# Keys, values and gates of all prompt tokens summed slice by slice with the tokens moving, in an 8-core decoder-layer kernel

## The chip, the cores and the metric

One Trainium2 chip, eight cores, each with its own program data and no traffic between them. The time is device microseconds of the slowest core, from its first instruction to its last; the span of a profiled core is the same thing seen by the hardware profiler, a little shorter. Engines are called PE (matmul), ACT, DVE, POOL, and SP for the queue that issues the weight loads.

## The reference, cut

```
xn = rmsnorm(x, n1g);  z = xn @ w_in                  # x: 512 prompt tokens, 8 x 8 sample tokens, D = 2048
bg, cg, xt, q, k, v, o, ig, fg = split(z)             # 3 x 1024, 4x128, 4x128, 4x256, 4x256, 4, 4
y_conv = rmsnorm(bg * conv3(cg * xt), conv_g)
h, C, n, m = mlstm(q, k, v, ig + b_i, logsigmoid(fg + b_f))   # decayed scores q.k over all earlier tokens, times v
x = x + concat(y_conv, sigmoid(o) * rmsnorm(h)) @ w_out
x = x + (silu(hn @ wg) * (hn @ wu)) @ wd;  hn = rmsnorm(x, n2g)      # FF = 5632
y = rmsnorm(x, final_g)
```

All in float32. It also returns the convolution tails and the memories C, n, m.

## The kernel before

Each core owns 64 prompt tokens and 8 sample tokens, 72 rows, and two halo rows for the convolution. It needs the other prompt tokens only for the scores and the value sums. All weights stream past each core in 400 pieces of 512 KB (two slices of 128 input rows by 512 columns). A list `STREAM` of (chunk, piece) gives their order: q, c0, x0, b0, kt, c1, x1, b1, o0, k, v0, v1, o1 (8 pieces each), then out0 to out3, then g and u of eleven FFN column blocks, then four down chunks of 22. SP issues the loads in that order; each waits (L351) until its place in SBUF is free. The places are dealt by hand-written keys: 8 from the start, some more as early tiles die, and 13 that open when the last head transpose `th1` is done.

float32 accuracy is had from three reduced-precision products. ACT rounds a piece to `whi` (L719), DVE subtracts to `wlo` (L966), and PE runs `hi*whi`, `lo*whi`, `hi*wlo` (L420 to L422) for each slice, the 72 rows as the stationary operand and 512 weight columns moving. There are only four `whi` places until late, so the split of a piece waits until the piece four ahead of it is used. ACT and DVE run in order; calls of `ahead(n)`, written into their programs, split all pieces up to n. `LAST[c] + LOOK` is four pieces beyond chunk c.

PE's first part, by order: transposes of normalised tokens into `xnT` (L456); per 128 tokens one full float32 product for the first head's keys, half its values and the gates (`own_kvg`, L393 with `kvg`), set between chunks; q; c0; x0; b0; then q is multiplied with the transposed key weights `kt` into `qk` (L529), so that scores come straight from `xnT` (`score`, L393 with `qk`, four of 64 products); mask sums (L543); c1, x1, b1; the denominators; eight `mix_tokens` (L393 with `sm`, `xr`), which weight the tokens by the scores; o0 and k between them; then v0, v1 applied to the mixed tokens `ymhi`, `ymlo`; s8, csum, num8, o1, and the head transposes th0, th1 (L444) inside out0. PSUM has four banks for numbered `USES` (bank is number mod 4) and four "wide" ones. A use opens only when the previous one in its bank has been read.

After x0 comes `tu0`, the transpose of `ut`, which DVE forms in `conv_in` after `ahead(LAST["x0"] + LOOK)`. In the order before, PE runs two `own_kvg` pieces and the sample gates between x0 and `tu0`, and scores 2 and 3 between x1 and `tu1`.

Of the kernel before, what the change touches and what calls it, by code (L numbers as in the profile page):

```python
# [20 lines left out]
ALU = mybir.AluOpType  # L21
# [5 lines left out]
P = 128  # L27
# [24 lines left out]
QW = 96  # L52
QPAD = H * T + QW - T

# [25 lines left out]
STREAM = [(c, j) for c in CHUNKS for j in range(pieces_of(c))]  # L80
# [4 lines left out]
SPLIT = [n for n, (c, _) in enumerate(STREAM) if c != "kt"]  # L85
SPLIT_OF = {n: i for i, n in enumerate(SPLIT)}
HI = 4
LOOK = 4
AHEAD = 6


USES = ["q", "c0", "tq", "x0", "gates8", "tu0", "b0", "tb0", "arow", "rel8", "c1", "spread0", "spread1", "acol", "x1",
        "tu1", "b1", "den", "tb1", "o0", "k", "memory", "tk", "v0", "v1", "v2", "v3", "s8", "csum"]
USES += ["o1", "th0", "th1"]
# [3 lines left out]
USES += [f"tf{FCH - 1}"] + [f"down{n}" for n in range(CH)]  # L98
USE = {x: n for n, x in enumerate(USES)}


X_ORDER = (ST - 1, ST, 0, 1, 2)
QJ = KT // 4
turn_banks = lambda ts: [(t, j) for t in ts for j in range(4 if t < ST else 1)]
OWN_TURNS, TURNS = len(turn_banks(X_ORDER[:2])), len(turn_banks(X_ORDER))
KVG_ORDER = (ST - 1, 0, 1, 2)
WIDE = turn_banks(X_ORDER[:2]) + [("kvg", ST - 1)] + turn_banks(X_ORDER[2:4]) + [("kvg", 0)] + turn_banks(X_ORDER[4:])
WIDE += [("kvg", t) for t in KVG_ORDER[2:]] + [("qk", h, j) for h in range(H) for j in range(QJ)]
WIDE += [("score", t) for t in range(ST)] + [("mixx", j) for j in range(KT // 2)]
MIXED = len(WIDE)  # L110
MIX_THIRDS = (0, 1, 2), (3, 4, 5), (6, 7)
# [5 lines left out]
def released(n):  # L117

    chunk, j = STREAM[n]
    if chunk == "kt":  # L120
        return "wide", WIDE_AT["qk", j // 2, 2 * (j % 2) + 1] + 1
    if n == LAST[chunk]:
        return "use", USE[{"v0": "v1", "v1": "v3"}.get(chunk, chunk)] + 1
    return "piece", sum(1 for m in range(n + 1) if STREAM[m][0] != "kt" and m != LAST[STREAM[m][0]])


def trunk(nc):
# [6 lines left out]
    w_kvg = dram("w_kvg", [P, KT * KVG])  # L134
# [8 lines left out]
    with ExitStack() as ctx:  # L143
# [13 lines left out]
        xr = place("xr", [P, ST, D])  # L157
        X1_0 = late[0]
        x1, yg = place("x1", [T, D], late), place("yg", [T, D], late)
        GF0 = late[0]  # L160
        gf = place("gf", [T, D], late)
        xo = nc.alloc_sbuf_tensor_at("xo", [T, D], F32, offset=base + GF0 - 4 * D)
        sg, hc = place("sg", [T, 2, N], late), place("hc", [T, 2, N], late)
        assert late[0] <= top[0]

        mix_at, hid_at = [top[0]], [top[0]]
        XT0 = top[0]
        xnT = place("xnT", [P, KT, SLOTS])
        XT1 = top[0]
# [5 lines left out]
        assert max(mix_at[0], xn2f_at[0]) <= top[0]  # L175

        A0 = top[0]
        kvg_at, qk_at, mixed_at = [A0], [A0], [A0]
        kvg, qk = place("kvg", [P, KT, KVG], kvg_at), place("qk", [P, KT, H, TL], qk_at)
        MASKS0 = max(kvg_at[0], qk_at[0])  # L180
        junk_at, masks_at = [MASKS0], [MASKS0]
        junk = place("junk", [P, D], junk_at)
        suffix, after = (place(n, [P, ST, SEQ], masks_at, F32R) for n in ("suffix", "after"))
        ymhi, ymlo = (place(n, [P, KT, H, T], mixed_at, F32R) for n in ("ymhi", "ymlo"))
        top[0] = max(masks_at[0], mixed_at[0])

        XS0 = top[0]
        early_at, heads_at = [top[0]], [top[0]]
        SD0 = top[0]
        sd, sw, sm = (place(n, [P, ST, H, TL]) for n in ("sd", "sw", "sm"))  # L190
        xs, index = place("xs", [TS, D], early_at), place("index_s", [P, 2, SEQ], early_at)
        hb, so = place("hb", [T, H, DV], heads_at), place("so", [T, H, DV], heads_at)
        vaug = place("vaug", [T, H, DV + 1], heads_at)
        top[0] = max(top[0], heads_at[0])
        A1 = top[0]
# [6 lines left out]
        ss, rs = place("ss", [P, ST + 1]), place("rs", [P, ST + 1])  # L202
# [9 lines left out]
        qT, kT, qa = place("qT", [P, QPAD]), place("kT", [P, H, T]), place("qa", [P, H, T])  # L212
        kv0 = place("kv0", [P, ST, 2 * P + 1])
        zc, ut, bt = place("zc", [TH, N]), place("ut", [TH, N]), place("bt", [TH, N])
        u, cv = place("u", [P, NG, UW]), place("cv", [P, PER, CW])
        yc, sq = place("yc", [P, NG, T]), place("sq", [P, NG, T])
        G = [P, ST + 1, H]
# [8 lines left out]
        spread = place("spread", [P, H, RW])  # L226
        nm_new, wk, kw = place("nm_new", [P, 1]), place("wk", [P, ST]), place("kw", [P, ST, P])
# [26 lines left out]
        places = [(n - R1, j, [], always) for j, n in enumerate(range(R1))]  # L254

        for start, end, highs, key, told, until in (
                (XS0, XS0 + 4 * D, 0, SLOT_OF["q", 0], [("wide", OWN_TURNS)], LAST["b0"]),
                (MASKS0, masks_at[0], 0, LAST["kt"], [("use", USE["rel8"] + 1)], LAST["b1"]),  # L260
                (SD0, SD0 + PIECE, 0, LAST["c1"] + 1, [("sw", 1)], LAST["v0"]),
                (SD0 + PIECE, SD0 + 2 * PIECE, 0, LAST["x1"], [("sm", ST)], LAST["o0"]),
                (XT0, XT1, 0, LAST["x1"], [("wide", WIDE_AT["score", ST - 1] + 1)], None),
                (X1_0, X1_0 + 4 * D, 0, LAST["k"], [("wide", MIXED)], LAST["out0"]),
                (GF0, late[0], 0, LAST["k"], [("wide", MIXED)], LAST["g0"]),
                (A0, mixed_at[0], 4, LAST["v1"], [("use", USE["v3"] + 1)], always),
                (mixed_at[0], A1, 0, LAST["o1"] + 2, [("use", USE["th1"] + 1)], always),
                (M0, M1, 0, LAST["o1"] + 2, [("use", USE["th1"] + 1)], always)):
            for i, off in enumerate(range(start, end - PIECE + 1, PIECE)):
                if start == XT0:  # L270
                    until = LAST["v1" if off < mix_at[0] else "o1" if off + PIECE > hid_at[0] else f"out{CH - 1}"]
# [19 lines left out]
        hi_at, hi_before = deal(SPLIT, hi_places)  # L291
        hi_of = {n: his[j] for n, j in hi_at.items()}
        load_no, loads = [], {}
        for j in at_of.values():
            loads[j] = loads.get(j, 0) + 1
            load_no.append(loads[j])
# [7 lines left out]
        bank = lambda use: ps[:, USE[use] % 4, :]  # L304
# [4 lines left out]
        x_in = [sem(f"x_in{t}") for t in range(ST + 1)]  # L309
# [33 lines left out]
        def _(sp):  # L343
# [5 lines left out]
            def load_weights(n):  # L349
                for what, count in before[n]:  # L350
                    sp.wait_ge(counter[what], count)  # L351
# [1167 lines left out]
```

## Time and profile before

| | us |
|---|---|
| median of 3 runs | 826.83 |
| lowest and highest run | 776.86, 843.58 |
| the profiled execution, its own time | 777.26 |
| its span on core 3 (slowest; the others 770.1 to 774.9) | 775.7 |
| PE busy, DVE busy, ACT busy | 701.1, 572.3, 467.7 |
| mean granted clock of PE over the cores | 0.972 to 0.978 |

Busy PE is 90% of the span, but PE is not the limit everywhere: a piece is 512 KB for the transfers and six products for PE, and which of the two is slower differs by stage. The table of the slices, the waits of the load queue and the order of time have to be read together.

### The profile page before, as it was taken

Reading aid. Unit: us, or ns where it says so; the run is one execution under the profiler, and the core shown is the slowest. Engines: PE = TensorE matmul, PEld = TensorE weight load, DVE = VectorE, ACT = ScalarE, POOL = GpSimd, SP = SyncE. Lnnn points to the kernel's source line nnn. Section 1 sums busy time; section 2 is a strip of 40 time slices with the busy share of each in tenths; the row PEclk is TensorE's granted clock in tenths of the full one; section 3 lists DMA queues with packets and bytes.
Section 4 is the critical chain, followed back from the end, with each engine's and each line's share of the span. In section 5 each row is a group of like instructions: output and inputs, shape, how many; then the busy total and the mean of one; then the engine's idle time right before and its main releaser. Section 6 shows DMA issues by size and latency. Waiting matters only on the chain.

```text
span 775.7 us, 11490 instructions; the slowest of 8 cores (770.1 to 775.7 us)
## 1 busy us (share of the span) xinstructions
PE 701.1 (90%) x3276; PEld 465.7 (60%) x3276; DVE 572.3 (74%) x671; ACT 467.7 (60%) x524; POOL 2.5 (0%) x13
## 2 busy tenths in 40 slices
PE   0878999999999988799799999999899879998984
PEld 0746777687677985466466666665555445665652
DVE  1557755745865687788799988888888859878784
ACT  2354542523456566576887877766677648667674
POOL 0000000000010000000000000000000000000000
PEclk9998999999999999899999999999999989999998
DMA  8981767675794798899999999999999999999991
GB/s 264 344 293 29 230 203 240 216 257 183 216 300 152 223 333 296 273 318 342 322 342 314 339 336 323 341 325 335 325 339 332 334 339 317 340 320 343 326 334 51
DMA packets 59917, 220.85 MB, mean 285 GB/s; under 512 B 6938, under 2 KB 7066, under 8 KB 59066
## 3 DMA queue, kind: packets, MB, share of 16 engines
q1 hardware_dynamic: 58840, 217.93, 85.4%
q10 hardware_dynamic: 1018, 2.19, 0.9%
q8 instruction: 29, 0.48, 0.2%
q14 instruction: 30, 0.25, 0.1%
HBM read 218.90 MB, written 1.20 MB: 284 GB/s over the span
## 4 chain that ended last, share of the span: by engine, by line
PE 59%; SPq 14%; DMA 12%; DVE 6%; issue 4%; ACT 3%; ACTq 0%; DVEq 0%
PE ps L420 14%; SPq L353 14%; PE ps L422 14%; PE ps L421 14%; PE ps L393 13%; DMA raw<-w_ffn 7%; DMA raw<-w_down 3%; DVE wlo L966 2%; DMA vecs_s<-vecs 2%; PE ps L529 2%; ACT whi L719 1%; DVE xnT L1019 1%; ACT junk L742 1%; PE ps L444 0%; PE ps L543 0%
## 5 line engine op out<-in xcount | busy, mean ns | idle before, releaser
L966 DVE TENSOR_TENSOR wlo<-raw,whi 128x1024 fp32r<-128x1024 f32 x392 | 464.5, 1222 | 79.1 <-ACT whi L719 72.4
L719 ACT ACTIVATE whi<-raw 128x1024 fp32r<-128x1024 f32 x392 | 404.3, 1057 | 150.9 <-PE ps L422 76.7
L420 PE MATMUL ps<-whi,xn2hi 128*72 128x512 f32 x352 | 140.2, 398 | 12.7 <-DVE wlo L966 12.3
L422 PE MATMUL ps<-wlo,xn2hi 128*72 128x512 f32 x352 | 139.2, 396 | 0.0
L421 PE MATMUL ps<-whi,xn2lo 128*72 128x512 f32 x352 | 138.8, 394 | 0.0
L420 PE MATMUL ps<-whi,hhi 128*72 128x512 f32 x176 | 71.1, 404 | 11.0 <-DVE wlo L966 11.0
L420 PEld LDWEIGHTS ps<-whi,xn2hi 128*72 128x72 f32 x352 | 50.0, 142 | 50.4 <-issue 22.0
L420 PE MATMUL ps<-whi,xohi 128*72 128x512 f32 (+1 forms) x160 | 64.9, 406 | 7.9 <-DVE wlo L966 7.9
L421 PE MATMUL ps<-whi,hlo 128*72 128x512 f32 x176 | 71.1, 404 | 0.0
L422 PE MATMUL ps<-wlo,hhi 128*72 128x512 f32 x176 | 70.9, 403 | 0.0
L422 PEld LDWEIGHTS ps<-wlo,xn2hi 128*72 128x72 f32 x352 | 50.0, 142 | 31.9 <-issue 0.6
L421 PEld LDWEIGHTS ps<-whi,xn2lo 128*72 128x72 f32 x352 | 50.1, 142 | 28.9 <-issue 0.6
L422 PE MATMUL ps<-wlo,xohi 128*72 128x512 f32 (+1 forms) x160 | 63.6, 398 | 0.0
L421 PE MATMUL ps<-whi,xolo 128*72 128x512 f32 (+1 forms) x160 | 63.4, 396 | 0.0
L420 PEld LDWEIGHTS ps<-whi,hhi 128*72 128x72 f32 x176 | 25.6, 145 | 29.9 <-issue 15.5
L393 PE MATMUL ps<-kvg,xnT 128*128 128x264 f32 (+1 forms) x160 | 36.5, 390 | 3.9 <-DVEq L1023 2.3
L420 PEld LDWEIGHTS ps<-whi,xohi 128*72 128x72 f32 (+1 forms) x160 | 23.0, 144 | 23.7 <-issue 10.8
L393 PEld LDWEIGHTS ps<-kvg,xnT 128*128 128x128 f32 (+1 forms) x160 | 29.9, 204 | 9.8 <-issue 4.1
L422 PEld LDWEIGHTS ps<-wlo,hhi 128*72 128x72 f32 x176 | 25.7, 146 | 16.5 <-issue 1.3
L421 PEld LDWEIGHTS ps<-whi,hlo 128*72 128x72 f32 x176 | 25.6, 145 | 15.7 <-issue 1.3
L422 PEld LDWEIGHTS ps<-wlo,xohi 128*72 128x72 f32 (+1 forms) x160 | 22.9, 143 | 14.5 <-issue 0.6
L420 PE MATMUL ps<-whi,mixhi 128*72 128x512 f32 x64 | 26.7, 417 | 5.4 <-DVE wlo L966 5.4
(251 smaller groups left out, 585.6 us busy)
## 6 DMA issues: line engine op xcount, KB each, us to landing
raw<-w_ffn SPq DMA_DIRECT2D x176, 512.0 KB, 18.9
raw<-w_down SPq DMA_DIRECT2D x88, 512.0 KB, 19.1
raw<-w_mix SPq DMA_DIRECT2D x48, 512.0 KB, 10.0
raw<-w_conv SPq DMA_DIRECT2D x48, 512.0 KB, 7.1
raw<-w_out SPq DMA_DIRECT2D x32, 512.0 KB, 11.5
xr<-x_slots SPq DMA_DIRECT2D x4, 1024.0 KB, 16.1
raw<-w_kt SPq DMA_DIRECT2D x8, 512.0 KB, 6.0
kvg<-w_kvg SPq DMA_DIRECT2D x1, 2112.0 KB, 15.7
```

The lines of the kernel that those rows point to most:

```text
L353: sp.dma_start(raws[at_of[n]][:].rearrange("p k c -> p (k c)"), arrays[chunk][j]).then_inc(w_in[at_of[n]], 16)
L393: mm = lambda out, w, x, k, n: pe.matmul(out, w, x, start=k == 0, stop=k == n - 1)
L420: pe.matmul(out, hi(k), whi[:, kk, c], start=k == 0, stop=False)
L421: pe.matmul(out, lo(k), whi[:, kk, c], start=False, stop=False)
L422: ins = pe.matmul(out, hi(k), wlo[:, kk, c], start=False, stop=k == last)
L529: ins = pe.matmul(wide("qk", h, j)[:, i * QW:(i + 1) * QW], w[:, c * P:(c + 1) * P], qT[:, h * T:h * T + QW], start=True, stop=True)
L719: act.activation(hi_of[piece][:], raws[at_of[piece]][:], ACT.Copy).then_inc(hi_ok, 1)
L742: act.activation(junk[0:n], src, ACT.Square, accum_out=ss[0:n, t:t + 1]).then_inc(sq_ok, 1)
L966: tt(los[j][:], raws[j][:], hi_of[piece][:].bitcast(F32), ALU.subtract).then_inc(lo_ok, 1)
L1019: tt(xnT[:, k, t * P:t * P + n], src[:, 0:per * n].rearrange("p (k s) -> p k s", s=n), V["g1"][:, k].unsqueeze(2).to_broadcast([P, per, n] ...
```

## The change

The stream becomes k, q, c0, x0, b0, c1, x1, b1, o0, then v0 and v1 alternating piece by piece, o1, and the rest as before: 392 pieces, without kt. The 16 input slices of raw tokens are transposed (four transposes each), scaled by g1 and split into `xThi`, `xTlo` (double-buffered); then each slice's weights are stationary and 512 tokens move: 12 products for the four heads' keys, 3 for the values, 2 for the gates, 2 for the sample keys (`keys_of`). All of it accumulates over 16 slices in PSUM and is read once. 1/rms is no longer multiplied into the tokens; it goes into scales of later evictions, into the score weights (`ms`) and the denominators (`rinv`). Scores are 32 small float32 products of `keysT` and q. Keys and values of head 0 are transposed back (`tk0`, `tv0`), the gates too (`tg`). `mix_tokens` and the value products go in eight steps of two slices, with `ymhi`, `ymlo` in a ring of four slices. 16 weight places are free from the start, fewer open in the middle, and 13 still open at `th1`.

```diff
-CHUNKS = ["q", "c0", "x0", "b0", "kt", "c1", "x1", "b1", "o0", "k", "v0", "v1", "o1"]
+CHUNKS = ["k", "q", "c0", "x0", "b0", "c1", "x1", "b1", "o0", "v0", "v1", "o1"]
...
+USES = ["q", "tg", "gates8", "c0", "tq", "tk0", "tv0", "k8", "x0", "tu0", "b0", "tk", "tb0", "arow", "rel8", "c1",
+        "spread0", "spread1", "acol", "x1", "tu1", "b1", "den", "o0", "tb1", "v0", "v1", "v2", "v3", "memory", "s8",
+        "csum", "o1", "th0", "th1"]
...
+                (I0, Y0, 0, LAST["o1"] + 2, [("use", USE["th1"] + 1)], always),
                 (M0, M1, 0, LAST["o1"] + 2, [("use", USE["th1"] + 1)], always)):
...
+                def three(out, hi, lo):
+                    pe.matmul(out, hi, xhi, start=k == 0, stop=False)
+                    pe.matmul(out, hi, xlo, start=False, stop=False)
+                    return pe.matmul(out, lo, xhi, start=False, stop=last)
+
+                for h in range(H):
+                    c = slice(h * DK, (h + 1) * DK)
+                    ins = three(wide("K", h), whi[:, c], wlo[:, c])
...
+                ins = three(bank("V"), vhi[:, k], vlo[:, k, 0:P])
...
+            for k in range(KT):
+                if k + 1 < KT:
+                    turn_tokens(k + 1)
+                keys_of(k)
+            open_use("q")
+            project("q", [(bank("q")[0:T, :], own_hi, own_lo, every)])
...
             with_halo("c0")
             pe.wait_ge(qtok_ok, 1)
             turn("tq", lambda h: tok[:, h * DK:(h + 1) * DK], T)
...
+            pe.matmul(bank("k8")[0:T, :], stack[:], keys16[:], start=True, stop=True).then_inc(use_ready, 1)
             with_halo("x0")
-            own_kvg(KVG_ORDER[3])
...
             pe.wait_ge(ut_ok, 1)
             turn("tu0", lambda i: ut[:, i * P:(i + 1) * P], TH)
             with_halo("b0")
...
-            score(0)
-            score(1)
+            pe.wait_ge(qT_ok, 1)
+            for i in range(ST // 2):
+                score(i)
             with_halo("x1")
-            score(2)
-            score(3)
             pe.wait_ge(ut_ok, 2)
             turn("tu1", lambda i: ut[:, i * P:(i + 1) * P], TH)
             own("b1")
...
+            mix_tokens(0)
+            for h in range(H):
+                open_use(f"v{h}")
+            for j in range(PIECES):
+                if j + 1 < PIECES:
+                    mix_tokens(j + 1)
+                values(j)
...
+            stt(gates[S8, ST, :], pair8[S8, :], ro[S8], V["bias"][S8], ALU.mult, ALU.add).then_inc(gates_ok, 1)
+            dve.wait_ge(gates_ok, 2)
...
             ahead(SLOT_OF["c0", LOOK - 1])
...
+            ahead(SLOT_OF["c0", LOOK])
             dve.wait_ge(ln_ok, 1)
...
+            ahead(SLOT_OF["c0", LOOK + 2])
+            dve.wait_ge(index_in, 16)
+            dve.wait_ge(use_ready, USE["gates8"] + 1)
+            for j in range(ST):
+                c = lambda n: C[n][:, j:j + 1]
+                ts(suffix[:, j, :], index[:, 0, :], c("slot"), c("own"), ALU.is_lt, ALU.subtract)
+                ins = ts(after[:, j, :], index[:, 1, :], c("natural"), None, ALU.is_lt)
+            ins.then_inc(masks_ok, 1)
+            ahead(LAST["c0"] + LOOK)
+            src, free = use("tq")
+            dve.tensor_copy(qT[:], src[:, 0:H * T]).then_inc(qT_ok, 1)
...
+            ahead(LAST["x0"] + LOOK)
+            conv_in(0)
```

## Rows read from the trace of the kernel before

**Rows 1.** The page's slices: GB/s moved, 40 slices of 19.4 us each.

```profile
GB/s 264 344 293 29 230 203 240 216 257 183 216 300 152 223 333 296 273 318 342 322 342 314 339 336 323 341 325 335 325 339 332 334 339 317 340 320 343 326 334 51
```

**Rows 2.** Stretches: busy of PE, PEld, DVE, ACT, POOL; granted clock, DMA share, GB/s.

```profile
45.00:58.00 13.00, 8.75 (x46) 5.89 (x44) 8.56 (x14) 6.38 (x10) 0.00 (x0) 0.87 0.80 277
...
650.00:750.00 100.00, 95.20 (x404) 57.18 (x403) 82.65 (x73) 68.29 (x71) 0.00 (x0) 0.98 1.00 333
```

**Rows 3.** Waits of the load queue: total us, times, longest us.

```profile
SPq L351 <- PE ps L422: 233.5, 116, 20.2
SPq L351 <- PE ps L444: 1.5, 1, 1.5
```

**Rows 4.** First waits of ACT and DVE for data, in order of time.

```profile
10.45 1.28 ACT L742 ACT_TABLE_LOAD   x1 [10.45 <-DMA xr<-x_slots]
...
18.13 0.15 DVE L985 TENSOR_SCALAR ss<-ss 128x1 f32<-128x1 f32 x1 [15.05 <-DMA vecs_s<-vecs]
```

**Rows 5.** PE in order of time: start us, us, line, operation, count (records).

```profile
48.68 0.43 PE L420 MATMUL ps<-whi,xohi 128*72 128x512 f32 x1 [3.33 <-DVE wlo L966]
...
50.03 0.63 PE L421 MATMUL ps<-whi,xolo 128*72 128x512 f32 x1
...
70.55 1.91 PE L456 MATMUL ps<-consts_s,xr 128*128 128x128 f32 x16
72.21 0.48 PE L420 MATMUL ps<-whi,xohi 128*74 128x512 f32 x1
...
83.37 0.42 PE L444 MATMUL ps<-consts_s,tok 72*128 72x72 f32 x4
83.62 7.33 PE L393 MATMUL ps<-kvg,xnT 128*128 128x264 f32 x32
```

**Rows 6.** PE in order of time, later stretches.

```profile
101.89 9.31 PE L393 MATMUL ps<-kvg,xnT 128*128 128x264 f32 x64
...
124.25 14.43 PE L529 MATMUL ps<-qT,raw 128*128 128x96 f32 x128
...
138.74 0.42 PE L543 MATMUL ps<-suffix,lf5hi 128*5 128x512 f32 x1
...
155.61 1.29 PE L566 MATMUL ps<-rows_s,consts_s 5*128 5x152 f32 x8
...
182.23 13.97 PE L393 MATMUL ps<-qk,xnT 128*128 128x256 f32 x64
...
260.60 0.42 PE L444 MATMUL ps<-consts_s,tok 72*128 72x72 f32 x4
...
283.35 0.62 PE L632 MATMUL ps<-qT,kT 128*72 128x8 f32 x8
...
310.95 0.69 PE L444 MATMUL ps<-consts_s,hb 72*128 72x72 f32 x8
```

**Rows 7.** Groups, 0 to 330 us: busy us, mean ns, idle before.

```profile
L966 DVE TENSOR_TENSOR wlo<-raw,whi 128x1024 fp32r<-128x1024 f32 x109 | 130.1, 1222 | 30.2 <-ACT whi L719 28.3 <-DVE yc L1082 0.3 <-DVE xnT L1019 0.3
L719 ACT ACTIVATE whi<-raw 128x1024 fp32r<-128x1024 f32 x110 | 113.6, 1056 | 66.2 <-PE ps L422 59.1 <-DVE state_s L1317 3.8 <-PE ps L575 1.4
L393 PE MATMUL ps<-sm,xr 128*128 128x256 f32 x128 | 28.1, 379 | 0.0
L529 PE MATMUL ps<-qT,raw 128*128 128x96 f32 x128 | 14.4, 275 | 0.0
```

**Rows 8.** DVE in order of time, 84 to 186 us.

```profile
85.99 0.54 DVE L1095 TENSOR_SCALAR suffix<-index_s,consts_s 128x512 fp32r<-128x512 f32 x1
...
89.00 0.48 DVE L1096 TENSOR_SCALAR after<-index_s,consts_s 128x512 fp32r<-128x512 f32 x1
...
111.30 0.16 DVE L1108 TENSOR_TENSOR gates<-ps,vecs_s 8x8 f32<-8x8 f32 x1 [1.86 <-PE ps L393]
...
117.32 4.63 DVE L966 TENSOR_TENSOR wlo<-raw,whi 128x1024 fp32r<-128x1024 f32 x4
...
184.85 0.68 DVE L1050 TENSOR_TENSOR ut<-zc,ps 74x512 f32<-74x512 f32 x1
```

More of the change, by code:

```diff
@@ L119, in released @@
     chunk, j = STREAM[n]
-    if chunk == "kt":
-        return "wide", WIDE_AT["qk", j // 2, 2 * (j % 2) + 1] + 1
     if n == LAST[chunk]:
-        return "use", USE[{"v0": "v1", "v1": "v3"}.get(chunk, chunk)] + 1
-    return "piece", sum(1 for m in range(n + 1) if STREAM[m][0] != "kt" and m != LAST[STREAM[m][0]])
+        return "use", USE[{"k": "K16", "v0": "v1", "v1": "v3"}.get(chunk, chunk)] + 1
+    return "piece", sum(1 for m in range(n + 1) if m != LAST[STREAM[m][0]])
 def trunk(nc):
@@ L174, in trunk @@
         xn2f = place("xn2f", [P, KT, T], xn2f_at)
[L175 to L195, printed above, removed]
+        assert mix_at[0] <= W0 and xn2f_at[0] <= W1
+        top[0] = A1
+        I0 = top[0]
+        so = place("so", [T, H, DV])
+        index = nc.alloc_sbuf_tensor_at("index_s", [P, 2, SEQ], F32, offset=base + I0)
+        HB0 = top[0]
+        hb, vaug = place("hb", [T, H, DV]), place("vaug", [T, H, DV + 1])
+        Y0 = top[0]
+        ymhi, ymlo = (place(n, [P, YK, H, T], None, F32R) for n in ("ymhi", "ymlo"))
+        I1 = top[0]
         xn2_at = [top[0]]
@@ L262, in trunk @@
[L262 to L267, printed above, removed]
+                (C0, C1, 0, -R1, [], LAST["c0"]),
@@ L290, in trunk @@
         at_of, before = deal(range(len(STREAM)), places)
-        hi_at, hi_before = deal(SPLIT, hi_places)
+        hi_at, hi_before = deal(range(len(STREAM)), hi_places)
         hi_of = {n: his[j] for n, j in hi_at.items()}
[L293 to L296, printed above, removed]
         C = {n: consts[:, s] for n, s in CONSTS.items()}
@@ L474, in score @@
+            def score(i):
+                open_wide("score", i)
+                for t in (2 * i, 2 * i + 1):
+                    for h in range(H):
+                        c = (t % 2) * H * TL + h * TL
+                        ins = pe.matmul(wide("score", i)[:, c:c + TL], keysT[:, h, t * P:(t + 1) * P],
+                                        qT[:, h * T:h * T + TL], start=True, stop=True)
                 ins.then_inc(wide_ready, 1)
@@ L764, in first, with tokens_high @@
-            def first(t):
-                square(t)
-                root(t)
-            ahead(LAST["q"] - 2)
-            keys_values(KVG_ORDER[0])
-            first(X_ORDER[2])
+                act.activation(junk[:].rearrange("p (q c) -> p q c", c=XQ), xr[:, 2 * half:2 * half + 2, t, :], ACT.Square,
+                               accum_out=ss[:, t, half:half + 1]).then_inc(sq_ok, 1)
+            def tokens_high(k):
+                if k % 4 == 0:
+                    act.wait_ge(vg_in[k // 4], 16)
+                    q = slice(k, k + 4)
+                    act.activation(ghl[:, q, 0:2 * H], vraw[:, q, P:VG], ACT.Copy)
+                    act.activation(vhi[:, q, :], vraw[:, q, 0:P], ACT.Copy).then_inc(vhi_ok, 1)
+                if k % KP == 0:
+                    ahead(SLOT_OF["k", k // KP])
+                src, _ = use(f"tr{k}")
+                if k >= 2:
+                    act.wait_ge(xT_used, k - 1)
+                act.activation(xThi[:, k % 2], src, ACT.Copy, scale=V["g1"][:, k:k + 1]).then_inc(xThi_ok, 1)
@@ new lines, in _ @@
+            for k in range(KT):
+                tokens_high(k)
+                if k in (2, 3):
+                    square_own(k - 2)
+                if k == 6:
+                    act.wait_ge(mso_ok, 1)
+                    act.activation(ro[:], mso[:], ACT.Sqrt).then_inc(ro_ok, 1)
+                if 8 <= k:
+                    square(k - 8)
+            ahead(LAST["k"] + LOOK - 1)
+            for h in (0, 2):
+                src, free = wide_use("K", h)
+                act.activation(keysT[:, h], src, ACT.Copy).then_inc(keys_act, 1)
@@ L833, in mixed_high @@
             def mixed_high(j):
+                if j >= YK // 2:
+                    what, count = released(SLOT_OF["v1", j - YK // 2])
+                    act.wait_ge(counter[what], count)
                 for k in range(2 * j, 2 * j + 2):
@@ L960, in ahead @@
             def ahead(n):
-                while split[0] < len(SPLIT) and SPLIT[split[0]] <= n:
-                    i, piece = split[0], SPLIT[split[0]]
-                    dve.wait_ge(hi_ok, i + 1)
+                while split[0] < len(STREAM) and split[0] <= n:
+                    piece = split[0]
+                    dve.wait_ge(hi_ok, piece + 1)
                     j = at_of[piece]
```

678 lines of the change are left out of this document (360 added, 318 removed).

## The prediction

> **What bounds the kernel now.** I read the slices of the span first. From the eighteenth slice on (330 us) the core moves 314 to 343 GB/s without a break until the last, while before that it swings between 29 and 344 [rows 1]. So the kernel has two parts. In the second a piece of 0.524 MB takes 0.524 / 0.333 = 1.57 us of transfer, and six products at 0.23 us make 1.4 us of PE; the 100 us from 650 show 404 products at 333 GB/s and a full transfer share [rows 2]. The transfers bound it. In the first part the load queue waits for places: 233.5 us in total for products, and one more wait, of 1.5 us, for L444, the head transposes [rows 3]. That short wait is the hinge. 13 places open only at `th1`, and the first load that needs one has 276 pieces behind it, itself counted, of 400. From there on the transfers never rest. The time is therefore the moment of `th1` (310.95 plus 0.4, or 311.4 [rows 6]) plus 276 pieces plus a tail.
>
> In the changed plan the places are dealt by the same rule. I worked it through the list: piece 116 of 392 is the first that waits for `th1`. 392 - 116 is again 276. The seven loads before it wait for pieces of o1, so they are out before `th1`. The 5.2 MB less (kt, half of the first product's weights, the second copy of the sample tokens) all lie ahead of that gate, where transfers idle anyway, and are worth nothing. **The forecast is thus a sum of PE's time up to `th1`, against 311.4.**
>
> **The start.** Before, the first 1 MB of tokens landed at 10.45 and the scale vectors, queued behind constants, at 18.0 [rows 4]. Now 0.6 MB of own rows and the small vectors go first. I take 7 us for their landing, then one serial chain of some 11.5 us (transposes, three evictions on DVE, three roundings on ACT, their rests, three DMA issues, the first split of 1.06 + 1.22 us [rows 7], the first token slice): products start at 18.5, between 15 and 22.
>
> **The new sum over slices.** 19 products of 512 columns per slice. The nearest row is the product of 72 stationary columns: c0 took 83.37 - 72.21 = 11.16 us for 48, 0.2325 each [rows 5]. The array's own time for 512 columns at 2.4 GHz is 0.213; that is the floor. The trace has no reduced-precision product with 128 stationary columns. The nearest with a full 128 x 128 load is L529: 64 products, 128 records in 14.27 us, so at most 0.1115 us per load-and-stream [rows 6]. If none of this hid behind the streaming, a product would take 0.213 + 0.1115 = 0.325. I take 0.232, since 128 columns that load in 0.11 fit behind 0.213 of streaming. Four transposes add 4 x 0.1175 (16 in about 1.9 us [rows 5]). 16 x (19 x 0.232 + 0.47) = 78.0. The first stretch runs at the lower level: after 3.33 us idle the pitch was 0.43 for 3.5 us [rows 5], 1.2 GHz, and the stretch's granted clock 0.87 [rows 2]. Plus 2. End: 98.5. ACT (about 3.5 us per slice with a square) and DVE (about 1.5) fit inside 4.9.
>
> **What stays.** Eight chunks q, c0, x0, b0, c1, x1, b1, o0 at 11.16: 89.3. Mixing 28.1 [rows 7]. The value products took 283.35 - 261.0 = 22.3 [rows 6]. The old first product (four times 7 to 10 us [rows 5, 6]), the q-key product (14.3 [rows 6, 7]), both score pairs (27.8) and chunk k (11.2) go, with the token transposes between them.
>
> **Small work, 21.4.** Sample gates and `tg` 2.3, as now (9.31 - 7.0 [rows 6]); four transposes back and `k8` 1.6; five row transposes 1.2; mask sums 5.7 (138.74 on); spreading 1.6 (155.61 on); 32 score products at 2 x 0.1115, 7.1; denominators 1.9.
>
> **Stalls that the new order makes, 27.2.** This is where I differ from a count of work.
> - q: ACT reads four banks after the last slice before it may split q3: 1.4.
> - c0: DVE now does the gate chain before and among the splits of c0. The chain from the last gate to the next split took 117.32 - 111.30 = 6.0 us, with a table load on ACT in it, and the masks took 3.5 (85.99 to 89.4) [rows 8]. Before, both lay beside `own_kvg` products that want no split. Walking the queue: 2.5 us before c0 starts (its first rest comes after the chain's head), 1.2 at piece 4, 1.7 at piece 5, 2.8 at piece 7, together 8.2. One more for a slow stretch of PE.
> - x0: it shares bank 0 with `tq`, and DVE copies that only after four splits of x0: 2.5.
> - `tu0`: the transpose waits for `ut`, and DVE makes `ut` after the split of b0's piece 3, whose `whi` place comes free with x0's last product. The trace has this wait, hidden: x1 ended at 182.2, the product for `ut` began at 184.85 and took 0.68 [rows 6, 8]. From x1's end to a transpose that can start are 3.4 us. The 14 us of scores 2 and 3 covered them (after x0 the 9.3 us of the old product did); now they are bare. 3.3 us idle was followed by the slow pitch [rows 5], 1.7 more. The same after x1: 10.2 in all.
> - `tb0` waits for ACT behind c1's fourth split, 1.9 (before it lay behind the q-key product); c1 0.5; o0 0.8 (the 5 us denominator chain on DVE ahead of its splits); last value step 0.7 (no mixing left to cover its splits).
>
> At nothing I cost the eight interleaved steps: 6.3 us of PE each (3.5 mixing, 2.8 values) against about 4.7 from the end of a mixing to its last split (1.1 ACT, 0.9 DVE, two splits of 1.2). Without that cover each us above 6.3 costs 8.
>
> **From the values to `th1`.** 311.4 - 283.35 = 28.1 as now, plus 2.3: `memory` shares a bank with v0 and waits for its reading, which stands behind four splits of o1 on ACT; then s8 and num8 follow later.
>
> **The sum.** 98.5 + 89.3 + 28.1 + 22.3 + 21.4 + 27.2 = 286.8 for the last value product (283.35 before), and 286.8 + 30.4 = 317.2 for `th1`, 5.8 later than 311.4. 777.26 + 5.8 = 783. The profiled execution lies at the lower end of the three runs (776.86 to 843.58); the median 826.83 is 6% above it. I forecast an execution like the profiled one. About 2%, 15.5 us, is what a measurement of this kernel tells from no change.
>
> **The rivals.**
> 1. *The stalls are cheap, and it is faster.* If DVE and ACT keep the four-piece lead, `ut` costs 1 us each instead of 5.1 and c0 2 instead of 9.2, then with x0, q and `tb0` near nothing about 21 to 28 us go: `th1` at 289 to 296, 755 to 762. For it: ACT sat idle 66 us and DVE 30 before splits in this part [rows 7]; the engines have the capacity. Against it: they are in order, and every wait above is an order, not a load. Faster by 2% needs 21 of the 27 us.
> 2. *The 128-column loads are not hidden; slower.* At 0.325 for 304 products the sum over slices grows by 304 x 0.093 = 28: 811. It decides from 0.265 per product on (9.8 us more). Against it: with 72 columns the pitch is 0.2325, and with an unhidden load it would be well above that. The Trainium skill (TensorE: Matmul & The Clock Gate, Part 3, what overlaps and what doesn't) says that a weight load overlaps products in flight only when it goes to another row group; here all use the whole array. By that rule this rival would hold. The same page's Part 2 says that the next tile's weights load into a background buffer while this one's product runs; by that the forecast holds, and the trace's 0.2325 agrees with it.
> 3. *The interleaved steps are set by ACT and DVE; slower.* Each step hands over between PE, ACT, DVE and POOL in a ring of four slices. If a step takes 8.3 instead of 6.3, 16 us: 799. It decides from about 7.5 on. For it: the wait of DVE for ACT, and of ACT for the mixing, is in every such step now; against it: the walk gives 1.6 us of room.
> 4. *The gate at `th1` isn't the hinge.* If transfers counted by bytes alone, 5.2 MB / 0.333 and a fuller early ring give 16 us less: 761. Against it: the 1.5 us wait [rows 3].
>
> **How the numbers follow.** Forecast 783, its own range 771 to 793: 0.42. Rival 1: 0.20. Rival 2: 0.13. Rival 3 and the like (a longer start, more slow clock): 0.18. Rival 4: 0.07. Faster is rivals 1 and 4, 0.27; slower is 2 and 3, 0.31; same 0.42. The range 757 to 808 leaves out the far ends of rivals 1 and 2. The sum's own spread comes from the start (3.5 us either way), the pitch and the ten stalls.
>
> **What would show it.** The order of time of PE: products of the first slices from about 18.5, pitch 0.232, the last near 98; c0 stretched from 11 to about 19 us with waits for `wlo`; idle of 3.4 us before both transposes of `ut`, released by DVE, with 0.43 pitch behind; steps of 6.3 us; the last value product near 287; the head transposes near 317. The load queue must show a wait of about 9 us for L444, and GB/s above 314 from there. Wrong would be: a pitch above 0.265, steps above 7.5 us, or a time that doesn't follow `th1`, such as an end well before `th1` + 465.

## The result, and the profile after

| | before | after |
|---|---|---|
| median, same chip (6 runs each) | 787.38 | 797.90 (797.17 to 800.58) |
| ratio of the undisturbed runs | | 1.0246, 95% interval 1.0221 to 1.0271: slower |
| the profiled execution | 777.26 | 797.52 |
| slowest and fastest core's span | 775.7, 770.1 | 795.9, 774.0 |

The ratio is one of undisturbed runs, and three of the six of the kernel before (797.15, 826.83 and 843.58) lie over 1.5% above its fastest and aren't among them. The forecast was 783, no change; the range of 757 to 808 holds 797.9, but a change of 2.5% wasn't forecast.

The first look is at the cores, spans and mean granted clock of the changed kernel:

```profile
core 2: 795.9 us, clock 0.924
core 3: 791.6 us, clock 0.930
core 4: 775.9 us, clock 0.963
core 5: 774.0 us, clock 0.965
core 6: 795.4 us, clock 0.925
core 7: 790.4 us, clock 0.927
```

Cores 4 and 5 end where all cores ended before (770 to 776). The other six (0 and 1 ended at 793.8 and 790.8) are 14 to 22 us later, with 0.033 to 0.041 less of mean clock. A single stretch by core shows where; columns as in [rows 2], core 2, then core 5:

```profile
225.00:300.00 75.00, 74.50 (x378) 62.75 (x377) 39.18 (x50) 34.61 (x46) 9.30 (x64) 0.81 0.65 204
...
225.00:300.00 75.00, 70.58 (x422) 59.18 (x420) 45.15 (x68) 38.18 (x59) 9.31 (x64) 1.00 0.66 206
```

0.81 x 2.4 GHz is 1.95 GHz, neither the upper nor the lower level. Cores 0 to 3 have it from about 160 us, 6 and 7 from about 180 us, and all keep it until 310 to 340. In the trace of before no core shows it: from 96 to 275 us all eight are granted 1.00, here core 3:

```profile
17.00:96.00 79.00, 67.50 (x299) 49.98 (x300) 50.74 (x68) 35.31 (x43) 0.20 (x1) 0.94 0.68 229
...
225.00:275.00 50.00, 50.00 (x291) 41.14 (x290) 33.71 (x39) 31.22 (x39) 0.00 (x0) 1.00 0.68 210
```

The Trainium skill (TensorE: Matmul & The Clock Gate, Part 1, the peak-current limiter) describes such a state, 13/16 of 2.4 GHz, imposed on a whole die while several of its cores run dense products, and not tripped by all-zero operands. The level agrees with this trace. The extent does not: on one die cores 4 and 5 keep 1.00 while 6 and 7 fall.

PE in order of time, first on core 5 (1.00), then on core 2 (0.81), is the test of the sum:

```profile
17.57 1.08 PE L483 MATMUL ps<-consts_s,xr 128*128 128x128 f32 x4 [6.05 <-DVEq L1089]
18.31 0.77 PE L498 MATMUL ps<-xThi,whi 128*128 128x512 f32 x1
...
92.31 0.40 PE L518 MATMUL ps<-wlo,x8hl 128*16 128x512 f32 x1
92.55 0.39 PE L498 MATMUL ps<-xThi,whi 128*128 128x512 f32 x1
...
96.92 0.39 PE L442 MATMUL ps<-whi,xohi 128*72 128x512 f32 x1
...
113.33 0.68 PE L442 MATMUL ps<-whi,xohi 128*74 128x512 f32 x1 [2.54 <-DVE wlo L1040]
113.80 0.63 PE L443 MATMUL ps<-whi,xolo 128*74 128x512 f32 x1
114.23 0.63 PE L444 MATMUL ps<-wlo,xohi 128*74 128x512 f32 x1
...
149.59 0.73 PE L466 MATMUL ps<-consts_s,ut 74*128 74x74 f32 x4 [3.45 <-DVE ut L1154]
...
183.29 3.79 PE L530 MATMUL ps<-qT,keysT 128*128 128x64 f32 x32
...
201.63 0.73 PE L466 MATMUL ps<-consts_s,ut 74*128 74x74 f32 x4 [3.44 <-DVE ut L1154]
...
281.19 0.28 PE L671 MATMUL ps<-wlo,ymhi 128*72 128x256 f32 x1
...
310.97 0.69 PE L466 MATMUL ps<-consts_s,hb 72*128 72x72 f32 x8
```

```profile
211.94 0.50 PE L466 MATMUL ps<-consts_s,ut 74*128 74x74 f32 x4 [3.45 <-DVE ut L1154]
...
217.62 0.43 PE L442 MATMUL ps<-whi,xohi 128*72 128x512 f32 x1
...
218.41 0.43 PE L442 MATMUL ps<-whi,xohi 128*72 128x512 f32 x1
...
297.90 0.34 PE L669 MATMUL ps<-whi,ymhi 128*72 128x256 f32 x1 [0.40 <-DVE wlo L1040]
...
331.40 0.68 PE L466 MATMUL ps<-consts_s,hb 72*128 72x72 f32 x8
```

On core 5 the order and the main waits are those of the prediction: start 18.3, pitch 0.23 with 128 stationary columns (from 92.31 to 92.55), 2.5 us before c0, 3.45 before each transpose of `ut` with slowed products behind, last value product at 281.5, `th1` at 311.0. Before, `th1` stood at 310.95 [rows 6] on core 3 and at 306.9 to 309.8 on the cores beside it. On core 2 all of this is there too, stretched: three products of 512 columns take 0.79 us (217.62 to 218.41) instead of 0.70. Core 2 is behind core 5 by 3.7 us at the start of c1, by 11.6 at the first mixing product and by 20.4 at `th1`. The mixing group [rows 7] took 28.1 us before and here 34.9 on core 2 and 29.0 on core 5:

```profile
L417 PE MATMUL ps<-sm,xr 128*128 128x256 f32 x128 | 34.9, 437 | 0.0
...
L417 PE MATMUL ps<-sm,xr 128*128 128x256 f32 x128 | 29.0, 380 | 0.0
```

The page's slices, granted clock and GB/s, and the waits of the load queue (core 2):

```profile
PEclk9999987977788887989999999999999989999998
...
GB/s 270 329 283 62 69 238 135 252 192 204 279 344 155 187 185 110 215 313 337 328 342 294 352 334 325 342 319 344 324 334 332 331 338 322 342 318 341 331 335 45
```

```profile
SPq L367 <- PE ps L444: 163.9, 97, 12.8
...
SPq L367 <- PE ps L466: 6.0, 1, 6.0
```

The transfers behave as foretold [rows 1, 3]: they swing until `th1` (the slices up to 330 us), the queue waits once for the head transposes (6.0 us, 9 were forecast), and from there they run near 333 GB/s. Span less `th1` is 461 to 465 us on all eight cores, whatever clock they had before it, and was 462 to 466 before the change. So the 20 us on the slow cores went into PE's work ahead of `th1` and nowhere else.

### The profile page after: what moved, and what is told of

Same layout as the page of the kernel before. It is cut to its first block, busy times and chain, and to the rows that moved or that the text cites. A ratio compares the mean times of both kernels' runs of the same rounds, so it can differ in the third digit from the quotient of the medians.

```text
span 795.9 us, 11799 instructions; the slowest of 8 cores (774.0 to 795.9 us)
## 1 busy us (share of the span) xinstructions
PE 725.1 (91%) x3194; PEld 467.4 (59%) x3194; DVE 571.3 (72%) x677; ACT 479.0 (60%) x549; POOL 10.2 (1%) x71
## 4 chain that ended last, share of the span: by engine, by line
PE 64%; DMA 17%; SPq 7%; DVE 5%; issue 4%; ACT 3%; ACTq 0%; DVEq 0%
PE ps L442 14%; PE ps L443 14%; PE ps L444 14%; DMA raw<-w_down 8%; DMA raw<-w_ffn 8%; SPq L371 6%; PE ps L417 5%; PE ps L498 2%; PE ps L499 2%; PE ps L500 2%; DVE wlo L1040 2%; ACT whi L781 2%; DMA raw<-w_mix 1%; PE ps L669 1%; PE ps L671 1%
## 5 line engine op out<-in xcount | busy, mean ns | idle before, releaser
L442 PE MATMUL ps<-whi,xn2hi 128*72 128x512 f32 x352 | 140.3, 399 | 12.0 <-DVE wlo L1040 11.7
L442 PE MATMUL ps<-whi,xohi 128*74 128x512 f32 (+1 forms) x144 | 64.6, 449 | 7.6 <-DVE wlo L1040 7.5
L443 PEld LDWEIGHTS ps<-whi,xn2lo 128*72 128x72 f32 x352 | 50.1, 142 | 28.1 <-issue 0.4
L443 PE MATMUL ps<-whi,xolo 128*74 128x512 f32 (+1 forms) x144 | 63.6, 441 | 0.0
L444 PE MATMUL ps<-wlo,xohi 128*74 128x512 f32 (+1 forms) x144 | 63.0, 438 | 0.0
L1086 DVE SCALAR_TENSOR_TENSOR xTlo<-ps,vecs_s,xThi 128x512 fp32r<-128x512 f32 x16 | 12.0, 750 | 41.1 <-ACT xThi L829 41.1
L442 PEld LDWEIGHTS ps<-whi,xohi 128*74 128x74 f32 (+1 forms) x144 | 23.7, 165 | 25.8 <-issue 14.6
L829 ACT ACTIVATE xThi<-ps,vecs_s 128x512 fp32r<-128x512 f32 x16 | 11.0, 687 | 44.3 <-PE ps L483 44.3
L417 PE MATMUL ps<-sm,xr 128*128 128x256 f32 x128 | 34.9, 437 | 0.0
L444 PEld LDWEIGHTS ps<-wlo,xohi 128*74 128x74 f32 (+1 forms) x144 | 23.7, 164 | 15.3 <-issue 3.3
```

Source lines behind the costliest of these rows:

```text
L417: mm = lambda out, w, x, k, n: pe.matmul(out, w, x, start=k == 0, stop=k == n - 1)
L442: pe.matmul(out, hi(k), whi[:, kk, c], start=k == 0, stop=False)
L443: pe.matmul(out, lo(k), whi[:, kk, c], start=False, stop=False)
L444: ins = pe.matmul(out, hi(k), wlo[:, kk, c], start=False, stop=k == last)
L829: act.activation(xThi[:, k % 2], src, ACT.Copy, scale=V["g1"][:, k:k + 1]).then_inc(xThi_ok, 1)
L1086: stt(xTlo[:, k % 2], src, V["g1"][:, k:k + 1], xThi[:, k % 2].bitcast(F32), ALU.mult, ALU.subtract).then_inc(xTlo_ok, 1)
```

## The experiments

Each group ran on one chip beside the kernel before. Cores fall in pairs (0 and 1, 2 and 3, ...); "fallen" below means a mean granted clock of the pair under 0.945. The chips differ: on that of the result and that of `again3` nearly all pairs of the changed kernel fell. On the four others a pair fell in 5 of 22 runs of the changed kernel, and in 21 of 72 of the kernel before.

**The change again, and halves of its data set to zero.** `control`, `again`, `again4` and `again5` are the changed kernel on four further chips; `zero_keys`, `zero_again`, `zero_sum` and `zero_sum5` are one kernel, `zero_own` and `zero_own5` another:

```diff
 # zero_keys and its repeats: moving tokens of the slice sum zero, so keys, values, gates are zero
-act.activation(xThi[:, k % 2], src, ACT.Copy, scale=V["g1"][:, k:k + 1])
+act.activation(xThi[:, k % 2], src, ACT.Copy, scale=0.0)
 # zero_own: both parts of the core's own tokens zero, so q, c, x, b, o and the mixed tokens are zero
-act.activation(xohi[:, k, :], xof[:, k, :], ACT.Copy)
+act.activation(xohi[:, k, :], xof[:, k, :], ACT.Copy, scale=0.0)
```

> The changed kernel once more, on the chip of the three beside it. In its first trace six of eight cores were granted 0.81 from about 160 or 180 us to 320, and two cores were granted 1.00; these two ended at 774 and 776, the others at 790 to 796. Every theory expects the same here: 795 to 801, with 0.81 on most cores in that stretch.

> The same instructions, but the tokens that move in the sum over slices are zero (scales of xThi and xTlo are 0), so keys, values and gates are zero: this part of the result is changed. Theory A (the load that 304 full-width products on all cores put on the chip brings the clock down afterwards): no 0.81 between 160 and 230, and 774 to 780. Theory B (the later stretch itself, c0 to o1 with hardly a full float32 product between, brings it down): 0.81 as before, 795 to 801. Theory C (the grant doesn't depend on the data at all): also 795 to 801. If only a part of the cores still falls, the answer lies between, by the number of cores.

Measured: control 788.90 (ratio 1.0025, interval 1.0004 to 1.0046), zero_keys 789.42 (1.0033, 1.0012 to 1.0054). Neither profile has a stretch at 0.81, so the theories say the same here, and nothing is told apart. That itself says something: on this chip the change costs a quarter of a per cent. One run of control and two of zero_keys have a pair near 0.93, with spans close to those of their other cores (786 and 790 beside up to 789 in control), so not every fall costs time.

> The changed kernel once more, as the base for the runs beside it on this chip. In its first execution six cores had a granted clock of 0.81 from about 160 or 180 us to about 330 us, and on another chip none had. Theory A (the chip decides): either picture can come, about 775 to 790 us with no stretch at 0.81 (ratio to before 1.000 to 1.005), about 797 with it (ratio 1.02 to 1.03). If the stretch at 0.81 is seen here, the head transposes th1 stand near 331 us on those cores, against 311 on cores without.

> Keys, values and gates are zero: the moving tokens of the slice sum are written as zero, all instructions stay. Theory A (the dense products of the slice sum, by what they switch, bring the clock of 0.81 later on): if the run beside it shows 0.81, this one shows 1.00 in 225 to 300 us and is 15 to 20 us shorter. Theory B (the stretch of chunks and mixing steps itself brings it): same clock and the same time within 2 us as the run beside it. If the run beside it shows no 0.81, both say the same time within 2 us, and nothing is told apart.

Measured: again 785.80 (1.0055, 1.0033 to 1.0076), zero_again 787.26 (1.0063, 1.0038 to 1.0089). No 0.81 in the profiles again. One run of zero_again, 841.70, has two pairs at 0.81 in the mean of the whole run, its slice sum of zeros included.

> The changed kernel as the base of this call: 796 to 802 us with three or four pairs of cores at 0.81 on a chip like two of the four so far, 785 to 790 us with none on one like the others.

> Keys, values and gates are zero: the moving tokens of the slice sum are written as zero, all instructions stay; the mixed tokens and values behind them are zero too, the chunks q, c, x, b and o are not. On a chip where the changed kernel shows 0.81 from 160 to 330 us. Theory A (the slice sum loads the supply and the clock falls behind it): no core, or one pair, at 0.81, mean clock 0.965, th1 near 313, 15 to 20 us shorter. Theory B (the chunks themselves bring it, where all cores run them together): mean clock 0.93 on three or four pairs and the time within 3 us of the base.

> The other half: the chip's own tokens are zero (their two parts are written as zero), so q, c, x, b and o and all that is mixed are zero, and the slice sum is not. Theory A: as the base, three or four pairs at 0.81. Theory B: no core at 0.81, 15 to 20 us shorter. If both kernels keep 1.00, either half alone is below what brings the fall and only both together reach it.

Measured: again4 784.88 and 785.61 in two of its four runs (the other two, at 829 and 834, have two pairs at 0.83 to 0.86), before 782.47; zero_sum 787.09 (1.0055), zero_own 785.56 (1.0051). The base doesn't show the fall, so again nothing is told apart.

> The changed kernel as the base of this call: 796 to 802 us with three or four pairs of cores at 0.81 on a chip like two of the five so far, 785 to 790 us with none on one like the other three.

> Keys, values and gates are zero, as in the run of that kind before. Theory A (the slice sum brings the fall): where the base has 0.81, this one has 0.96 to 0.97 of mean clock on every core or all but one pair, and is 15 to 20 us shorter. Theory B (the chunks bring it): clock and time of the base, within 3 us.

> The chip's own tokens are zero, as in the run of that kind before: the chunks and all that is mixed multiply zeros, the slice sum does not. Theory A: clock and time of the base, within 3 us. Theory B: 0.96 to 0.97 on all cores, 15 to 20 us shorter. If both keep the full clock where the base does not, it takes both halves.

Measured: again5 786.87 and 787.93 in two of its four runs (805.55 and 848.07 in the others), before 787.03; zero_sum5 788.71 (1.0025), zero_own5 789.81 (1.0040). One thing came out of the profiled execution of zero_sum5, spans and then the stretch from 225 to 275 us on core 1:

```profile
core 0: 789.9 us, clock 0.932
core 1: 797.9 us, clock 0.923
core 2: 781.2 us, clock 0.965
```

```profile
225.00:275.00 50.00, 48.76 (x252) 41.66 (x251) 24.19 (x33) 21.42 (x29) 6.98 (x48) 0.84 0.67 205
...
250.00:275.00 25.00, 25.00 (x142) 22.82 (x141) 12.03 (x16) 10.36 (x15) 4.17 (x29) 0.81 0.63 178
```

A pair of cores falls to 0.81 (from about 235 us on) although its slice sum multiplied zeros, and the mixing multiplies scores of zero too. A slice sum with real data is thus not needed for the fall. That the chunks bring it isn't shown: zero_own never fell in 13 runs, but the changed kernel stayed up in 17 of 22 on these four chips as well. No kernel here has zeros in all its products, so none shows what that would do.

**The change and before on a chip that has the fall.**

> The changed kernel on a further chip, as the base of this call. Theory A (whether the clock falls to 0.81 is a matter of chip and kernel together): on a chip like the first it shows 0.81 on most cores from about 170 to 330 us, 796 to 801 us, ratio 1.02 to 1.03; on one like the other two 785 to 790 us, ratio 1.000 to 1.008.

> The kernel before, unchanged, for its trace on the same chip as the run beside it. If the changed kernel shows 0.81 here: theory A (the change brings it) has 1.00 in this trace from 97 to 275 us and th1 near 309 us; the rival (the chip brings it to both) has 0.81 here too and th1 near 330. If it does not: the two differ by waits and by stretches at the lower level only; the sum then expects this trace to have some 10 us less of slowed products ahead of th1 (4 against 14), th1 at 307 to 311 us, and a span 461 to 470 us behind it, as for the changed kernel.

Measured: again3 801.76, before_here 801.98, before 798.66 beside them. Spans and clock, cores 0 to 3 of before_here, then stretches of core 0, one of core 2, and `th1` on core 0 and on core 2:

```profile
core 0: 791.1 us, clock 0.906
core 1: 796.4 us, clock 0.903
core 2: 776.8 us, clock 0.973
core 3: 778.1 us, clock 0.970
```

```profile
17.00:96.00 79.00, 68.72 (x294) 50.92 (x295) 49.76 (x67) 34.55 (x42) 0.20 (x1) 0.83 0.70 226
...
112.00:200.00 88.00, 88.00 (x449) 66.39 (x448) 46.24 (x102) 33.39 (x43) 0.00 (x0) 0.81 0.65 200
...
225.00:250.00 25.00, 25.00 (x117) 19.04 (x116) 17.38 (x24) 13.25 (x17) 2.15 (x8) 1.00 0.84 268
```

```profile
112.00:200.00 88.00, 86.39 (x479) 65.66 (x478) 50.17 (x115) 34.34 (x44) 0.00 (x0) 1.00 0.67 208
```

```profile
330.06 0.76 PE L444 MATMUL ps<-consts_s,hb 72*128 72x72 f32 x8
...
310.62 0.67 PE L444 MATMUL ps<-consts_s,hb 72*128 72x72 f32 x8
```

The kernel before falls too, but at another time. Its pair has 0.81 from about 35 us to 195, then 1.00 until about 285, and 0.81 once more until about 440; `th1` of core 0 is 19.4 us later than on core 2, and the pair's spans are 791 and 796. In again3's profile the same pair falls as early (0.84 from 17 to 96 us on core 0), while cores 2 to 7 fall as in the result, from between 140 and 180 us, and have 0.81 from 225 to 275. No trace of the kernel before has 0.81 between 200 and 275 us. Over the runs on this chip, 25 of 52 pairs of the kernel before had a mean clock under 0.945, and 53 of 56 pairs of the changed kernel and its two delayed forms; on the first chip 20 of 24 of the changed kernel. (Three of the 25 have spans of 773 to 779, so their fall cost nothing.) The time is that of the slowest core, so on this chip one fallen pair already costs the kernel before what the changed one pays. The change isn't needed for 0.81; that more pairs fall with it is seen on this chip, and on the first as far as one trace and six runs of the kernel before go.

**Is `th1` the gate?** 43 products more in front of o1, or in front of g5 in the FFN:

```diff
+            for i in range(43):
+                pe.matmul(bank("o1")[0:T, :], xohi[:, 0, 0:T], xohi[...][:, 0:N], start=True, stop=True)
 # delay_g5: the same 43 with xn2hi into bank("g5"), behind open_use("g5")
```

> The changed kernel with 43 more products of 512 columns ahead of o1, into a bank that o1 overwrites: 43 x 0.232 = 10.0 us of TensorE ahead of th1, no transfer more. Theory of the gate (the end stands 276 pieces behind th1): th1 10 us later, time +9 to +11 us. Rival 4 of the prediction (th1 no hinge, the transfers run on through): +0 to +3 us.

> The changed kernel with the same 43 products ahead of g5, in the stretch where the transfers are the bound: 10.0 us of TensorE, behind th1. Theory of the gate: TensorE has 5 us of each 100 to spare from 500 us on and 9 of each 100 from 600 us on, and eight pieces of buffering, so the transfers stop for a part of it at most: +0 to +5 us. Rival (TensorE is the bound there too): +9 to +11 us.

Measured against again3 (801.76; lowest 799.12): delay_o1 815.20 (811.28), so 12 to 13 more where 9 to 11 were expected, and delay_g5 808.39 (801.16), 2 to 7 more where 0 to 5 were. The profiles are cleaner, since all three have cores 2 to 7 at 0.81 from 225 to 275 us: `th1` on core 2 of again3, delay_o1 and delay_g5, and the inserted work in delay_o1:

```profile
333.50 0.76 PE L466 MATMUL ps<-consts_s,hb 72*128 72x72 f32 x8
```

```profile
310.97 11.69 PE L713 MATMUL ps<-xohi 128*72 128x512 f32 x43
...
338.34 0.70 PE L466 MATMUL ps<-consts_s,hb 72*128 72x72 f32 x8
```

```profile
330.39 0.76 PE L466 MATMUL ps<-consts_s,hb 72*128 72x72 f32 x8
```

The products took 11.7 us, but o1's waits for `wlo` vanished behind them (1.7 on core 2), and the clock was back at 1.00 sooner. Over cores 2 to 7 `th1` is 6.5 us later in the mean and the span 7.9. The same products in the FFN move the mean span by 0.1 us. The end follows `th1`, and 10 us of PE behind it cost nothing there; rival 4 falls. Two more traces say the same. In again3 cores 4 and 5 keep 0.81 until about 510 us, with PE at 97% and the transfers at 326 GB/s, and still end 464 and 465 us after `th1`, as the others do (here core 4):

```profile
340.00:450.00 110.00, 106.62 (x412) 65.34 (x413) 90.64 (x93) 77.14 (x89) 0.00 (x0) 0.80 1.00 326
```

In before_dense (below) `th1` stands at 377 to 380 us, some 69 later than in the trace of before, and the end comes 469 to 472 us after it. So in these traces a low clock costs time ahead of `th1` and none behind it. The medians of this chip scatter too much to give the 10 us exactly (the three single runs of delay_g5 above 808 have a pair at 0.90).

**Dense products in the kernel before.** 304 products of 512 columns with 128 stationary ones, ahead of q:

```diff
+            pe.wait_ge(hi_ok, 1)
+            for i in range(304):
+                pe.matmul(bank("q"), his[0][:, 0, 0:P], his[0][:, 1, :], start=i == 0, stop=i == 303)
             own("q")
```

> The kernel before with 304 products of 128 stationary and 512 moving columns of real weights put ahead of q: 304 x 0.232 = 70.5 us of PE more, everything else unchanged. Theory A: the clock falls to 0.81 some 60 us after them too, so that the time grows by 70 plus up to 20, to 860 to 870. Theory B: the clock stays as in the kernel before, and the time grows by 70 or a little less (transfers that waited catch up): 840 to 848.

Measured: 852.23 in the profiled run, 872.82 to 875.38 in the others, beside 787.99. One row of it, PE on core 0:

```profile
39.81 66.58 PE L498 MATMUL ps<-whi 128*128 128x512 f32 x293
```

The dense block runs at 0.23 per product, at 1.00 on all cores. In the profiled run no core falls to 0.81 behind it, and the time grows by 64 us, where the block takes 69. In each of the four other runs one pair of cores has a mean clock of 0.942 to 0.949, where the others have 0.970 to 0.982, and that pair is some 20 us longer (871.0 and 871.4 beside 843 to 852 in one of them). That is the size of the fall to 0.81 in the traces. Beside it, the kernel before fell in 9 of 25 runs on this chip and the changed one in 1 of 10. So a dense block may bring the fall, but five runs are few, and the slice sum of the changed kernel, just as dense, did not bring it here.

**Taking the waits away.** `sched` puts the masks behind the first `ut`, both `ut` ahead of the last two splits, and the copy of q's transpose two splits earlier. `swap` puts b0 and b1 between x and the transpose of `ut`. `best` adds to that c0's first splits ahead of the gate chain and the masks behind `ut`:

```diff
 # sched, on DVE (the same for x1)
-            ahead(LAST["x0"] + LOOK)
+            ahead(LAST["x0"] + LOOK - 2)
             conv_in(0)
+            ahead(LAST["x0"] + LOOK)
 # swap, on PE (the same for b1, tu1)
+            with_halo("b0")
             pe.wait_ge(ut_ok, 1)
             turn("tu0", lambda i: ut[:, i * P:(i + 1) * P], TH)
-            with_halo("b0")
 # best, on DVE ahead of use("tg"), and on ACT ahead of use("q")
+            ahead(LAST["q"] + 2)
```

> The changed kernel with three moves on the vector engine's queue: the masks go from between the splits of c0 to after the first ut, the copy of q's transpose goes two splits earlier, and both ut products go ahead of the last two splits. By the walk of the queue: the wait before each ut transpose falls from 3.45 to about 1.1 us and the slow stretch behind it goes (4 us each), c0's last wait goes (2.7), x0's wait shrinks. The last head transpose comes 8 to 12 us earlier, and by the gate at th1 the time falls by the same 8 to 12, to 786 to 790. If the gate were not the hinge, the time would stay at 798.

> The changed kernel with the chunks b0 and b1 ahead of the transposes tu0 and tu1 on TensorE (and b1's splits ahead of VectorE's taps), so that VectorE's ut is written while TensorE multiplies. Theory of the sum (th1 is the gate, 464 us behind it in every case): the two waits of 3.45 us go, and with them some 1 to 3 us of lowered clock behind each (0.93 in 150 to 175 us now): th1 8 to 12 us earlier, and the time as much below that of the changed kernel in this call. Rival (the wait comes back as another: TensorE on bt, on splits late behind the taps): th1 less than 3 us earlier. Rival (transfers bound, th1 no gate): th1 earlier, the time the same within 1 us.

> As the run with the chunks ahead of the transposes, and besides: c0's first two splits ahead of VectorE's gates, and the masks behind the first ut. The waits before c0 (2.5 us) and inside it (2.7 us) go, and the clock there (0.78 in 112 to 135 us) rises towards 1.00, which is another 4 us: th1 8 to 10 us before that of the run with the swap alone, time as much lower; against before 13 to 20 us faster on a chip that grants the full clock. Rival (the gate moves: with th1 earlier than the transfers ahead of it allow, the last places are not open for lack of landed pieces): gain stops at some 10 us.

Measured: sched 785.11 (ratio to before 0.9964, interval 0.9938 to 0.9991) beside 788.90 for the changed kernel; swap 783.17 (1.0024) and best 783.72 (1.0028) beside 785.80; a single run of sched (823) and one of best (825) have two pairs at 0.83 to 0.87. `th1`, mean over the cores, is 308.5 in sched against 313.0 in control, 309.8 in swap and 310.4 in best against 314.4 in again. So 4 to 5 us of PE come back in sched and swap, half of what was expected, and 2 to 4 us of time (in swap and best the intervals overlap with that of the changed kernel, 1.0033 to 1.0076). best was to bring 8 to 10 us beyond swap and brought none. Where the rest went is seen on core 5 of swap, in the waits in brackets:

```profile
201.98 0.42 PE L442 MATMUL ps<-whi,xohi 128*72 128x512 f32 x1 [1.63 <-DVE wlo L1040]
213.42 0.43 PE L442 MATMUL ps<-whi,xohi 128*72 128x512 f32 x1 [3.68 <-DVE wlo L1040]
222.63 0.42 PE L442 MATMUL ps<-whi,xohi 128*72 128x512 f32 x1 [1.91 <-DVE wlo L1040]
```

Both waits for `ut` are gone, and 7.2 us of waits for splits stand in b1 and o0, where there were 1.6 and 1.2 (core 5 of again). DVE is busy for 22 of 25 us from 200 to 225 already in the changed kernel: there it is the limit, and what the order saves PE gives back. In best the waits at c0 shrink to 1.3 us, and 2.8 appear ahead of b0, also for `wlo`.

## Why the prediction missed

The step that failed is the pricing of **what stays**: eight chunks at 11.16, mixing 28.1 and values 22.3, taken at the granted clock of the trace of before, 1.00. On six of the eight cores, and so for the time, that work ran at 0.81 from c1 on: c1 took 12.8 us on core 2 (174.1 to 186.9) where core 5 took 11.3, mixing 34.9 instead of 29.0. The sum of core 2 came 20.4 us higher by it. No rival had it either; rival 3 named "more slow clock" only beside its steps. The time of 799 that this rival gave is near the measured one by luck, as its mechanism isn't there: the step of PE takes 6.3 us on core 5, and 7.35 on core 2 without a wait, by the clock. By luck too the range holds the measured time.

The other steps, on core 5 with the full clock (the forecast in brackets where two numbers stand):
- **The gate.** Right. Span less `th1` is 461 to 465 in the profiled run of the result and 461 to 473 in the other profiles, and delay_o1, delay_g5 and the slow cores of again3 show it.
- **The start and the sum over slices.** 18.3 (18.5) and 96.9 (98.5). The pitch with 128 stationary columns is 0.23; rival 2 falls.
- **Stalls.** Most places and lengths were right: 2.5 and 2.7 at c0, 3.45 twice for `ut`, 1.8 at `tb0`, 1.2 at o0. But x0's wait was 0.3 us and not 2.5, q's 1.4 didn't come, and inside c0 there were 3.0 us and not 5.7. Not priced in full was what follows a wait: from 97 to 280 us the pitch above 0.233 adds up to about 8 us on core 5 against about 1 on core 3 of before; 4.4 was allowed. The waits of core 5 up to the last value product are 17 us, so with the 8 the term comes to 25 instead of 27.2, partly by errors that cancel. Rival 1 falls, since the `ut` and c0 waits weren't cheap.
- **Small work.** The 32 score products took 3.8 us, not 7.1: 0.118 each, where twice 0.1115 was taken.
- **The sum.** 281.5 against 286.8 for the last value product, 311.4 (310.97 plus the prediction's 0.4) against 317.2 for `th1`. So on a core with the full clock the sum was 5.8 us too high, 3.3 of it from the score products and 1.6 from the start and the slices, and the change cost core 5 next to nothing: its span is 774.0, and the mean before was 773.2.

On the four chips where the fall is rare the changed kernel is 0.3 to 0.6% slower than before (1.0025 and 1.0055 where intervals exist), so 2 to 4 us; the forecast there was 0.7%. The slowest of eight cores matters in this: `th1` on `again` runs from 310.8 to 318.8, since the cores differ in how long products stay at the lower level behind a wait (the stretch from 175 to 200 us has 0.80 on core 3 and 1.00 on core 0).

Open: what makes pairs fall, and why on two chips more of them fall in the changed kernel; on the four others it doesn't show (5 of 22 runs beside 21 of 72). It keeps PE at 99% from 17 to 97 us where the old one had 86%, but zero data there didn't prevent a fall of one pair in zero_sum5 and of two in zero_again, and the dense block in the kernel before gave no clear answer. A zero_sum and a zero_own on a chip with the fall would tell; the chips of those runs rarely had it. So the 2.5% is shown to be the clock's: it sets six runs with three or four fallen pairs each against undisturbed ones, and one run of the kernel before on that chip, left out of the ratio, took 797.15 itself. That the change brings the fall isn't shown.

## To carry to other kernels

A sum of PE's work on all eight cores needs a line for the granted clock, at 1.00 and at 0.81, since the slowest pair sets the time: here 150 us at 0.81 ahead of `th1` were 20 us, while moving the waits gave 4 to 5. Ask too where the low clock lies: behind the gate it cost nothing. Look at the cores before anything else, and repeat a kernel on another chip before blaming its edits. Waits made by the order can be moved, but only into a stretch where the engine waited for has room.

## What the runs showed of the hardware that was not expected

- A granted clock of 0.81 (1.95 GHz) held for some 150 us at a time, and for some 350 on cores 4 and 5 of again3, always on both cores of a pair and not always on the whole die, on two of six chips for most runs of the changed kernel. In the result's profile it was over by 340 us, while the FFN from 450 to 600 us was granted 1.00 with PE 97% busy on core 2; in again3 cores 4 and 5 had it in the FFN too.
- At 0.81 a product of 512 columns comes every 0.263 us, where it is 0.2325 at full clock: 13% more. A step of mixing and values grows by 17% (7.35 and 6.27 us).
- What a wait leaves behind differs. After 2.54 us idle the pitch was 0.43 instead of 0.23 (from 113.33 on). After 3.44 us ahead of `tu1` the transposes took 0.73 us in the changed kernel's core 5 (201.63), and 0.45 on core 5 of again, at the upper level, though the wait is the same:

```profile
210.07 0.45 PE L466 MATMUL ps<-consts_s,ut 74*128 74x74 f32 x4 [3.44 <-DVE ut L1154]
```
